# Dilated attention in queries split by residue modulo 16, eight strided products in each half

### What is the reference?

```python
p = x @ w_in                                   # [q | k | v | a | g]
for (window, dil) in ((128, 1), (512, 4), (2048, 16)):
    s = (q . k at distances 0, dil, ..., window) * 128 ** -0.5
    o_i, lse_i = softmax(s) @ v, logsumexp(s)  # 8 heads of 128
o = sum_i softmax_i(lse_i) * o_i               # combined by the denominators
u = a * sigmoid(g)
c = silu(layer_norm(causal_depthwise_conv(u, width=31)))
h = layer_norm(alpha * x + concat(o, c) @ w_out)
y = layer_norm(alpha * h + square(relu(h @ w_up)) @ w_down)
```

### What does the change do?

A half of the queries is no longer 512 neighbours but the positions whose residue modulo 16 is 0 to 7 (half 0) or 8 to 15 (half 1), 8 queries out of each 16. Item 5 then has 8 products of 64 columns in place of 16 of 32, for the scores and for the values, and writes to PSUM with a step of 8. A block of 128 neighbouring keys meets 64 columns for each block of queries, and the segments of items 0 to 4 become 12 in a half, where there were 8. Invalid keys of the first half of a prompt are removed by masks that differ by core, where before the denominator product had a matrix `val` of its own; so each item has one denominator product. The masks are 2176 columns, not 3584. Q is put in the new order by its copy out of PSUM, and the convolution's output by the SiLU, with 4 instructions for each channel, not 6. The column pieces of the convolution and of Q are multiples of 16. In `back_order` two steps of the first LayerNorm are taken at each step of the output projection, where it was one for the subtract and multiply steps. The host puts x and the outputs in the new order.

```diff
-CT3 = [(0, 354), (354, 354), (708, 354)]
+CT3 = [(0, 352), (352, 352), (704, 358)]
+Q3 = [(0, 352), (352, 352), (704, 328)]
 T3 = [(0, 344), (344, 344), (688, 344)]
-SEGS = [[(0, 0, 4)], [(-1, 0, 4)], [(-2, 0, 3), (3, 3, 4)], [(-4, 0, 1), (1, 1, 4)], [(-3, 0, 2), (2, 2, 4)]]
+
+
+SEGS = [[(0, 0, 5), (5, 5, 8)], [(-1, 0, 4), (4, 4, 8)], [(-2, 0, 3), (3, 3, 8)],
+        [(-3, 0, 2), (2, 2, 7), (7, 7, 8)], [(-4, 0, 1), (1, 1, 6), (6, 6, 8)]]
+
+STRIP = [5, 1, 2, 3, 4]
+MW = 13 * 64
...
-SILU_PIECES = [[(0, 354, 0, 0)], [(354, 512, 0, 354), (512, 708, 1, 0)],
-               [(708, 1024, 1, 196), (1054, 1058, 0, 512), (1058, 1062, 1, 512)]]
...
-            drain(2 if todo and todo[0][0] == "hT" else 1)
+            drain(2)
...
-    mask_d = din("mask", [128, 7, 512])
-    val_d = din("val", [128, 2, 128])
+    mask_d = din("mask", [128, 2 * MW + 512])
...
-    def cls(ap):
-        return ap.rearrange("p (x r) -> p r x", r=16)
+    def cls(ap, r=16):
+        return ap.rearrange("p (x r) -> p r x", r=r)
+
+    def by_half(ap):
+
+        return ap.rearrange("p (x f r) -> p x f r", f=2, r=8)
+
+    def mask_of(b, f):
+        if b == 5:
+            return masks[:, 2 * MW:2 * MW + 512]
+        return masks[:, f * MW + 64 * STRIP[b]:f * MW + 64 * STRIP[b] + 512]
...
-            for ti, (t0, n) in enumerate(T3):
+            for ti, (t0, n) in enumerate(Q3):
...
                     for rel, i0, i1 in SEGS[b]:
-                        j = 8 + 4 * f + rel
-                        mm = pe.h.matmul(bk[:, i0 * 128:i1 * 128], KT[:, h, j * 128:(j + 1) * 128],
-                                         qv[:, i0 * 128:i1 * 128], start=True, stop=True)
+                        j = 8 + rel
+                        mm = pe.h.matmul(bk[:, i0 * 64:i1 * 64], KT[:, h, j * 128:(j + 1) * 128],
+                                         qv[:, i0 * 64:i1 * 64], start=True, stop=True)
                 else:
                     kv = cls(KT[:, h, :])
                     pe.wait_ge("qc", h, f)
-                    for r in range(16):
-                        mm = pe.h.matmul(bk[:, r * 32:(r + 1) * 32], kv[:, r, :],
-                                         qc[f][:, r * 32:(r + 1) * 32], start=True, stop=True)
+                    for r in range(8):
+                        mm = pe.h.matmul(bk[:, r * 64:(r + 1) * 64], kv[:, 8 * f + r, :],
+                                         qc[f][:, r * 64:(r + 1) * 64], start=True, stop=True)
...
                 if b == 5:
-                    pe.h.matmul(cls(banks[db]), val[:, 1, :], e.rearrange("p (r x) -> p r x", r=16),
+                    pe.h.matmul(cls(banks[db], 8), ones_b, e.rearrange("p (r x) -> p r x", r=8),
                                 start=False, stop=True).then_inc(*M.up("att", "dn", n))
                     pe.wait_ge("v16_%d" % (h // 2 % 2), h // 2)
-                    for r in range(16):
-                        mm = pe.h.matmul(cls(banks[ob])[:, r, :], v16[h // 2 % 2][:, r, h % 2 * 128:(h % 2 + 1) * 128],
-                                         e[:, r * 32:(r + 1) * 32], start=False, stop=(r == 15))
+                    for r in range(8):
+                        mm = pe.h.matmul(cls(banks[ob], 8)[:, r, :],
+                                         v16[h // 2 % 2][:, 8 * f + r, h % 2 * 128:(h % 2 + 1) * 128],
+                                         e[:, r * 64:(r + 1) * 64], start=False, stop=(r == 7))
                     held[ob] = ("oA", h, f)
                     held[db] = ("lnd", h, f)
                 else:
-                    if f == 1 or b == 0:
-                        pe.h.matmul(banks[db], ones_b, e, start=(b == 0), stop=False)
-                    else:
-                        for rel, i0, i1 in SEGS[b]:
-                            pe.h.matmul(banks[db][:, i0 * 128:i1 * 128], val[:, 0, :] if rel < 0 else ones_b,
-                                        e[:, i0 * 128:i1 * 128], start=False, stop=False)
+                    pe.h.matmul(banks[db], ones_b, e, start=(b == 0), stop=False)
+
                     for rel, i0, i1 in SEGS[b]:
-                        j = 8 + 4 * f + rel
-                        mm = pe.h.matmul(banks[ob][:, i0 * 128:i1 * 128], VN[:, j, h * 128:(h + 1) * 128],
-                                         e[:, i0 * 128:i1 * 128], start=(b == 0), stop=False)
+                        j = 8 + rel
+                        mm = pe.h.matmul(banks[ob][:, i0 * 64:i1 * 64], VN[:, j, h * 128:(h + 1) * 128],
+                                         e[:, i0 * 64:i1 * 64], start=(b == 0 and i0 == 0), stop=False)
...
-            for a0, a1, f, o0 in SILU_PIECES[q]:
-                act.h.activation(out=cB[f][:, ch, o0:o0 + a1 - a0], in_=cacc[:, ch, a0:a1], func=AF.Silu,
-                                 bias=pch[:, ch, 33:34], scale=pch[:, ch, 32:33]).then_inc(*M.up("silu", q, ch))
+            n = min(n, NP - t0)
+            pieces = [(cB_both[:, :, ch, t0 // 2:(t0 + n) // 2].rearrange("p f (x r) -> p x f r", r=8),
+                       by_half(cacc[:, ch, t0:t0 + n]))]
+            if q == 2:
+                pieces.append((cB_both[:, :, ch, 512:HALF], cacc[:, ch, CE - NS:CE].rearrange("p (f s) -> p f s", f=2)))
+            for o, i_ in pieces:
+                act.h.activation(out=o, in_=i_, func=AF.Silu, bias=pch[:, ch, 33:34], scale=pch[:, ch, 32:33]) \
+                    .then_inc(*M.up("silu", q, ch))
...
-            for ti, (t0, n) in enumerate(T3):
-                k = 3 * h + ti
+            for ti, (t0, n) in enumerate(Q3):
+                k, b, nk = 3 * h + ti, FB[("q", h, ti)], min(n, NP - t0)
                 act.wait_ge("pj", "q", h, ti)
-                act.h.copy(out=QT[:, h, t0:t0 + n], in_=ps(FB[("q", h, ti)], n)).then_inc(*M.up("qt", h, ti))
+                act.h.copy(out=QT[:, h, 0:NP].rearrange("p (f x r) -> p x f r", f=2, r=8)[:, t0 // 16:(t0 + nk) // 16],
+                           in_=by_half(ps(b, nk))).then_inc(*M.up("qt", h, ti))
+                if nk < n:
+                    act.h.copy(out=QT[:, h, NP:NT], in_=banks[b][:, nk:n]).then_inc(*M.up("qt", h, ti))
...
-                    dve.h.tensor_copy(out=qc[f].rearrange("p (r x) -> p r x", r=16),
-                                      in_=cls(QT[:, h, f * 512:(f + 1) * 512])).then_inc(*M.up("qc", h, f))
+                    dve.h.tensor_copy(out=qc[f].rearrange("p (r x) -> p r x", r=8),
+                                      in_=cls(QT[:, h, f * 512:(f + 1) * 512], 8)).then_inc(*M.up("qc", h, f))
...
-                dve.h.tensor_tensor(out=EP[n % 6], in0=EP[n % 6], in1=masks[:, b if b < 5 else 5 + f, :], op=ALU.mult) \
+                dve.h.tensor_tensor(out=EP[n % 6], in0=EP[n % 6], in1=mask_of(b, f), op=ALU.mult) \
...
-ORDER = np.concatenate([np.arange(512), NP + np.arange(4), 512 + np.arange(512), NP + 4 + np.arange(4)])
+ORDER = np.concatenate([a for f in range(2) for a in
+                        ((16 * np.arange(64)[:, None] + 8 * f + np.arange(8)).reshape(-1), NP + 4 * f + np.arange(4))])
...
     for f in range(2):
-        mask[:, 5 + f, :] = (p <= 64 + 32 * f + x).astype(np.float32)
+        for k in range(13):
+            if k >= 5 or half == 1:
+                mask[:, f * MW + 64 * k:f * MW + 64 * (k + 1)] = \
+                    _mult14(128 * (k % 5) + c // 8 * 16 + 8 * f + c % 8 - p)
+    x = np.arange(512)[None, :] % 64
+    mask[:, 2 * MW:] = (p <= 64 + x) & ((p >= 64) | (half == 1))
```

More of the change, by code:

```diff
@@ L454, in _build @@
     Es = [small("Es%d" % i, [128, 144], BF16, 288) for i in range(2)]
-    val = small("val_s", [128, 2, 128], BF16, 512)
     rc = [small("rc%d" % i, [128, 1], F32, 4) for i in range(4)]
@@ L476, in _build @@
     Q1 = at("Q1", TMP + 1440, [128, CE], F32)
-    csq = [at("csq%d" % i, TMP + i * 9952, [128, 354], F32) for i in range(2)]
+    csq = [at("csq%d" % i, TMP + i * 9952, [128, 358], F32) for i in range(2)]
     KT = at("KT", KTO, [128, 8, 2048], BF16)
@@ L481, in _build @@
     u6c = at("u6c", SL + 20480, [128, 1092], BF16)
-    masks = at("masks", SL + 16448, [128, 7, 512], BF16)
+    masks = at("masks", SL + 16448, [128, 2 * MW + 512], BF16)
     QT = at("QT", XC, [128, 8, NT], BF16)
-    cB = [at("cB%d" % i, XC + 16640 + i * 8320, [128, 8, ROW], BF16) for i in range(2)]
+    cB_both = at("cB", XC + 16640, [128, 2, 8, ROW], BF16)
+    cB = [cB_both[:, f] for f in range(2)]
     kv_off = [XO + 16640, XO + 24896, CV + 25152, SL, SL + 8224]
@@ L567, in pool_front @@
         pool.h.dma_start(out=msam, in_=msam_d).then_inc(*M.up16("msam", 0))
-        pool.h.dma_start(out=val, in_=val_d).then_inc(*M.up16("val", 0))
         for ch in range(8):
@@ L822, in pe_att @@
                     pe.wait_ge("ms", 1)
-                    pe.wait_ge("val", 0)
                     pe.wait_ge("vc", h // 2, 15, 1)
                 if b == 5:
-                    pe.h.matmul(cls(banks[db]), val[:, 1, :], e.rearrange("p (r x) -> p r x", r=16),
+                    pe.h.matmul(cls(banks[db], 8), ones_b, e.rearrange("p (r x) -> p r x", r=8),
```

(21 more changed lines are left out.)

### Where does the old version spend its time?

How to read it: one execution, slowest core, us unless ns; L and a number is a source line. 1 busy time by engine, 2 the same in 40 slices (tenths; PEclk the granted TensorE clock), 3 DMA queues, 4 the chain that set the end, 5 groups by cost and what they waited for, 6 DMA issues and landing times.

```text
span 1586.0 us, 32441 instructions; the slowest of 8 cores (1574.5 to 1586.0 us)
## 1 busy us (share of the span) xinstructions
PE 1510.7 (95%) x12280; PEld 1138.3 (72%) x12280; DVE 942.9 (59%) x1336; ACT 521.8 (33%) x1066; POOL 337.6 (21%) x310
## 2 busy tenths in 40 slices
PE   4999999999989899889999999999999999999986
PEld 3766557887657687678678687786786877765775
DVE  0599999999556436663545454454454444442774
ACT  0001222433867512383024042050240420402566
POOL 3000000000021134312042051240420512301342
PEclk9999999999989999999999999999999999999998
DMA  9995984566499761625444744646447444592122
GB/s 138 141 165 95 160 143 98 120 108 123 62 157 174 146 139 47 136 61 123 91 74 88 132 81 71 141 83 123 91 81 133 81 80 81 110 182 57 54 83 81
DMA packets 85623, 171.75 MB, mean 108 GB/s; under 512 B 25520, under 2 KB 66384, under 8 KB 76256
## 3 DMA queue, kind: packets, MB, share of 16 engines
q0 software_dynamic: 43152, 114.53, 45.3%
q1 hardware_dynamic: 42320, 55.15, 13.6%
HBM read 260.80 MB, written 40.19 MB: 190 GB/s over the span
## 4 chain that ended last, share of the span: by engine, by line
PE 82%; DMA 7%; DVE 4%; issue 3%; ACT 2%; POOL 1%; DVEq 0%; ACTq 0%; POOLq 0%; SPq 0%
PE psum L1437 25%; PE psum L705 24%; PE psum L1357 13%; PE psum L1356 12%; PE psum L1364 5%; DMA slots<-winP 3%; DMA vc<-cvP 3%; DVE acc L1650 2%; DMA xr<-xTP 1%; DMA v<-vscr 1%; DVE acc L1623 1%; ACT acc L1594 1%; PE psum L804 1%; DVE acc L1743 1%; PE psum L1480 1%
## 5 line engine op out<-in xcount | busy, mean ns | idle before, releaser
L1437 PE MATMUL psum<-hid,raw 128*128 128x344 bf16 x2688 | 393.3, 309 | 1.6 <-ACT hid L1565 1.6
L1437 PEld LDWEIGHTS psum<-hid,raw 128*128 128x128 bf16 x2688 | 262.9, 98 | 130.3 <-issue 1.9
L1047 DVE SCALAR_TENSOR_TENSOR cacc<-u_ext,pch_s,cacc 128x1062 f32<-128x1062 bf16 x210 | 264.5, 1318 | 1.1
L1736 DVE TENSOR_TENSOR acc<-psum,acc 128x344 f32<-128x344 f32 x240 | 124.0, 517 | 152.7 <-PE psum L1437 152.7
L705 PE MATMUL psum<-xo_s,slots 128*128 128x344 bf16 (+2 forms) x1344 | 200.2, 311 | 1.3 <-DMA slots<-winP 1.3
L705 PEld LDWEIGHTS psum<-xo_s,slots 128*128 128x128 bf16 x1344 | 131.4, 98 | 69.9 <-issue 2.0
L1554 ACT COPY tmp<-psum 128x516 f32<-128x516 f32 x72 | 42.1, 585 | 369.8 <-PE psum L1357 369.8
L1266 POOL TENSOR_TENSOR ln_Q<-ln_Q,tmp 128x172 f32<-128x172 f32 (+5 forms) x105 | 97.5, 932 | 173.5 <-ACT tmp L1588 89.5
L1304 POOL TENSOR_TENSOR raw<-raw 128x2048 bf16<-128x2048 bf16 x24 | 97.7, 4070 | 134.6 <-DVE X L1680 134.6
L551 POOL DMA_DIRECT2D slots<-winP x36 | 19.2, 541 | 370.0 <-PE psum L705 331.6
L1560 ACT ACTIVATE tmp<-tmp 128x516 f32<-128x516 f32 x96 | 60.6, 631 | 93.5 <-DVE tmp L1706 60.5
(11 more groups left out here) (202 smaller groups left out, 2734.3 us busy)
## 6 DMA issues: line engine op xcount, KB each, us to landing
raw<-wupP POOLq DMA_DIRECT2D x32, 1024.0 KB, 8.8
raw<-wdnP POOLq DMA_DIRECT2D x28, 1024.0 KB, 7.9
slots<-winP POOLq DMA_DIRECT2D x36, 512.0 KB, 10.9
wo<-woutP POOLq DMA_DIRECT2D x16, 512.0 KB, 19.9
ks<-ck SPq DMA_DIRECT2D x8, 1020.0 KB, 10.9
vs<-cv SPq DMA_DIRECT2D x8, 1020.0 KB, 14.8
koutT<-kst SPq DMA_DIRECT2D x24, 172.0 KB, 5.3
xr<-xTP SPq DMA_DIRECT2D x16, 258.0 KB, 7.7
```

What stands on the lines that cost most here:

```text
L1047: dve.h.scalar_tensor_tensor(out=o, in0=i_, scalar=pch[:, ch, j:j + 1], in1=o, op0=ALU.mult, op1=ALU.add).then_inc(*M.up("tap", ch, j))
L1437: mm = pe.h.matmul(ps(b, n), w[:, (1, 0, 3, 2)[2 * h2 + f2], j % 2, p, :], hid[(4 * blk + p) % 5][:, f2, t0:t0 + n], start=(k == 0), stop= ...
L1736: dve.h.tensor_tensor(out=a, in0=p, in1=a, op=ALU.add).then_inc(*M.up("acc", *step))
```

### How fast was the old version?

| | |
|---|---|
| median of runs | 1590.39 us |
| profiled execution | 1587.09 us, its span 1586.0 us on the slowest core |
| TensorE busy | 1510.7 us, 95% of the span |
| VectorE, ScalarE busy | 942.9 us (59%), 521.8 us (33%) |
| attention | about 438 to 549 us of the span |
| output projection | from 550.5 us |

### Faster or slower?

New time over old: 0.9943, so faster.

The changed kernel takes 1581.78 us (median of its runs), the kernel before 1591.02 us beside it; ratio 0.9943, 95% interval 0.9928 to 0.9958, so 6.7 to 11.5 us less.

The account below looks back on a forecast made before the run. TensorE was taken to set the attention's pace, with a cache load limiting the gain. Of 14 us saved, 2 let through, 1 from earlier start and 3.5 behind the load, less 1 for ScalarE, gave 5.5: 1585.0 us, range 1578.0 to 1589.5.

Parts of the forecast that it names:

- LayerNorm term: Output projection: first LayerNorm's steps in pairs move the same VectorE work; 8.2 us of accumulation waits may change 2 us either way, counted 0.
- The danger that the forecast named: Projection: pairs of 2.6 us VectorE steps hold up accumulation and PSUM banks, adding 5 us or more; attention's gain lost: 1594 us.
- Score products: Attention: strided score products halve from 16 to 8 at 60 ns each, saving 0.48 us per (head, half) unit.
- Value products and denominator: Attention: halved value products save 0.26 us a unit if pitch ignores width; denominator write stepping by 8 saves 1 us in all.
- The extra segments: Attention: the four extra segments of the near blocks hide under the same 512 columns, costing nothing.
- Earlier start: Before the attention: LayerNorm and the convolution's SiLU need fewer ScalarE pieces, worth about 1 us.
- Transfers eat a large part of it: Attention: cache load landing at 517.3 us gets no faster; of some 8 us saved before it, 2 us come through.
- ScalarE's pace: Attention: ScalarE, with six exponentials and two norm instructions per unit, 4.8 us, takes about 1 us of the gain.

### Why the range held and the LayerNorm term was missed

**The outcome and its cause.** The change took 9.2 us off 1591.0 us. About half came from the new attention, above all its fewer strided products, and half from the order of the first LayerNorm's steps. With the pairs of steps alone the kernel took 1584.82 us against 1591.71, 7.6 us less by the ratio of the runs (4.8 to 10.5), with the new attention alone 1585.21 us, 5.3 us less (3.5 to 7.2). The forecast was 5.4 us less (1585.0 us, range 1578.0 to 1589.5), so direction and range held; the size was too small, because one term was put at zero that took 3.2 to 5.4 us out of the projection in the traces.

**The step that failed: "LayerNorm's steps in pairs move the same VectorE work", counted as 0 with 2 us either way.** The work is the same, its place is not. At 630 to 650 us of the kernel before, the feed-forward weight loads are under way and the x tiles that VectorE adds come late. On the median core VectorE is idle for them for 8.5 us (2.8 us with the pairs), while it still has the second half of the LayerNorm steps to do; these then lie on the path that ends last. The chain of the kernel before, on its slowest core, had shown this (start, duration, what; the shorter rows between the steps are left out):

```profile
636.38 16.18 DMA xr<-xTP
653.41 2.30 DVE acc L1650
658.02 2.65 DVE acc L1650
662.96 2.65 DVE acc L1650
667.91 2.65 DVE acc L1650
```

In the stretch between the attention's last value product and the statistics product of the projection's middle column tile, TensorE was idle for 11.7 us on the median core and for 6.9 with the pairs. Its waits for VectorE's accumulation, which frees its PSUM banks, fell from 6.3 to 4.0 us (mean of the cores), and the wait for the sums of that statistics product from 3.1 to 0.9. Core 2 shows it by window, (us, TensorE, TensorE's weight loads, VectorE, ScalarE and GpSimd busy, granted clock, DMA share, GB/s), first the kernel before, then the pairs alone:

```profile
630.00:650.00 20.00, 19.83 (x184) 15.46 (x181) 9.96 (x18) 8.71 (x16) 8.43 (x12) 1.00 0.84 163
650.00:672.00 22.00, 13.58 (x128) 10.54 (x128) 20.09 (x27) 7.29 (x15) 9.48 (x12) 1.00 0.50 109
```

```profile
630.00:650.00 20.00, 17.08 (x154) 13.06 (x152) 18.62 (x21) 6.91 (x15) 8.77 (x13) 1.00 0.73 159
650.00:672.00 22.00, 18.58 (x184) 15.05 (x182) 14.77 (x30) 10.23 (x23) 10.76 (x16) 1.00 0.71 165
```

VectorE is busy 9.96 us of 20 and then 20.09 of 22 before; with pairs it is 18.62 and 14.77, and TensorE is busy 18.58 us in the last window, not 13.58 (over both windows 35.66 and 33.40). The stretch took 127.15 us with single steps and 121.80 with pairs on the median core; on the new attention it was 127.15 and 123.95. The test: with the first weight loads moved to the last four blocks of the last column tile the same stretch took 119.75 us with single steps and 120.00 with pairs, and VectorE waited for no x tile in either. The whole kernel was even then 6.5 us faster with pairs (one run each), 4.1 us of it behind the stretch; why is not shown. The danger that the forecast named, that pairs of long VectorE steps hold up the accumulation, is real but small: with nothing starved TensorE's waits for it were 3.2 us with pairs and 1.0 with single steps. By the Trainium skill, page "DMA: Bandwidth & Descriptors", section "Issuing engines are not separate DMA queues", transfers from different issuing engines run on the same 16 DMA engines and interleave. The trace agrees: the x tiles are issued by SyncE and the weights by GpSimd, and the wait for x tiles went from 8.5 us to none when the weights moved.

**Score products: right.** The 16 strided score products took 0.96 us of each (head, half), the 8 take 0.47 us; 0.48 was forecast.

**Value products and denominator: wrong.** That a product costs the same time from its start to the next (its pitch) whatever its width held only for the scores. Sixteen value products of 32 columns took 0.51 us, 32 ns each; eight of 64 columns take 0.46 us, 57 ns each, so 0.05 us is saved and not 0.26. The denominator product with a stepped write took 0.39 us for its 512 columns at a step of 16 and takes 0.39 us at a step of 8, while the plain one of 512 columns takes 0.22 us from start to start; the microsecond put down for it did not come. That the stepped write also sets the value products' pitch fits with this, but was not tried alone: 32 more columns cost 25 ns more, 0.78 ns a column, and the stepped denominator's 0.39 us is 0.76 ns a column. Over the 16 units (head and half) the strided products give 16 x (0.49 + 0.05) = 8.6 us, where 12.8 us were forecast with the denominator's.

**The extra segments: not quite hidden.** The products with the blocks of neighbouring keys are 12 in a half, where they were 8, and were taken as free. With the samples' cache loads cut to an eighth in both kernels, so that no transfer was waited for, they took 39.6 us in all from start to start, where they had taken 38.4: about 1.2 us more (median core).

**Earlier start: right in kind, too small.** The first value product came at 438.0 us on the median core, where it was 440.6: 2.6 us, and not 1. ScalarE, with fewer pieces ahead of the attention, began its first exponential at 435.83 us on core 7, where it had been 438.54.

**Transfers eat a large part of it: right in kind, near in size by luck.** The forecast let 5.5 us through at the attention's end. Four traces with the old attention and full loads end it at 545.4, 548.4, 549.2 and 550.3 us (median core), two with the new one at 544.05 and 545.7; middle against middle 3.9 us (548.8 less 544.9). With the samples' cache loads cut to an eighth in both kernels, the old attention ends at 544.5 and the new one at 535.9 us, 8.6 us apart, and the whole change is worth 14.1 us and not 9.2. So some 4.7 us (8.6 less 3.9) of the attention's gain are spent waiting: on the slowest core of the changed kernel 6.0 us for the gathered values, where it was 0.8 us, and 4.7 us for a cache load, where there was none. The forecast placed this at the cache load alone (which lands at 517.2 us by its row, not 517.3); the value gather at the start of the attention takes nearly as much, 2.4 us against 3.0 on the median core. And two errors met: the gain before transfers was put at 12.8 us, after 1 us for ScalarE, and was 8.6; the transfers' share was put at 7.3 us and was 4.7.

**The clock takes a share.** During and behind the 6.0 us wait the granted clock of that core (core 0) falls: it is 1.00 up to 449 us and 0.50, which is 1.2 GHz, from 452 to 461 us; over 445 to 460 us that is 0.71 on average, where the same core of the kernel before has 0.96 and the changed kernel with the small cache loads 0.89. The Trainium skill, page "TensorE: Matmul & The Clock Gate", section "HAM oscillation — how this bites in real kernels", tells of matmuls that wait for transfers and come back at the low clock; the trace agrees with that.

**ScalarE's pace: right in kind, too small.** Six waits for the mask of the strided item, the last of each head and half, 3.1 us in all where there was one of 0.5 us, stay with the small cache loads too. In the timeline the mask follows the exponential at once, and ScalarE has run its two norm instructions (0.59 and 0.63 us) just before that; 1 us had been counted. These 2.6 us undo the earlier start.

**Why the profiles showed 4 to 5 us and the clockings 9.** The profiled execution of the kernel before was one in which the attention ended 3 to 5 us earlier than in the other three traces of the same attention; TensorE's waits for the gather and the caches in it are 0.4 and 0.2 us on the median core, where they are 0.8 and 1.1 with the pairs alone and 2.4 and 0.5 with the weights late and single steps. Summing the two stages over all traces, 3.9 us for the attention and 4.0 us for the stretch (127.15 less 123.15, the middle of three traces of each order), gives 7.9 us, inside the 6.7 to 11.5 us that were timed.

### To carry to other kernels

A step of an engine that is not the bottleneck is not free to sit anywhere: find the next stretch in which that engine will be starved or in which transfers will be dense, and have the steps done before it. Fewer and wider strided products paid by their count here where the weights were read at a step (60 ns at either width), and hardly where the output was written at a step (32 ns, then 57), so read the pitch of each kind from the timeline before multiplying. Where a stage's transfers are near their rate, a part of what is saved in it turns into waits (here 4.7 of 8.6 us), and lighter loads in both kernels show how much is hidden.

### What had not been expected of the hardware

- A product with 64 moving columns, packed weights and a PSUM write at a step of 8 float32 has a pitch of 57 ns; with 32 columns and a step of 16 it was 32 ns. A 512-column product with either step takes 0.39 us, a plain one 0.22 us.
- A weight load read from SBUF at a step of 16 bfloat16 takes 165 ns in the records (median of core 7, the same before and after), a packed one 98 ns (of the value products before; 125 ns with their 64 columns after), and the product of the strided one has a pitch of 59 to 60 ns with 32 and with 64 columns.
- The same attention code with the same loads ended between 542.5 and 552.9 us on the eight cores of one execution (with the pairs alone), by how late the value gather (up to 5.0 us of waiting) and the cache loads (up to 5.7 us) came. With the samples' cache loads cut to an eighth the spread was 542.4 to 547.0 us.
